# Convolution of four channel tiles as 64 products of 32x32 blocks, and a new order of the work around it

## The chip, the cores and the metric

One Trainium2 chip; the kernel runs on its 8 cores, one batch element each, with no exchange between them. The metric is the device time of the slowest core in microseconds (us). The granted TensorE clock is given as a share of full speed, where 1.00 is 2.4 GHz and 0.50 is 1.2 GHz.

## The reference

```python
proj = x @ w_in                     # 2048 x 1024 by 1024 x 5120
x_m, z_m, q_a, k_a, v_a, z_a, q_c, z_c = _split_cols(proj, IN_SPLITS)
x_conv = jax.nn.silu(_causal_conv(x_m, mlstm_conv_w, mlstm_conv_b))   # 4 taps per channel
q_m = _blockdiag(x_conv, mlstm_wq)
k_m = _blockdiag(x_conv, mlstm_wk)
v_m = _blockdiag(x_m, mlstm_wv)
gates = jnp.concatenate([q_m, k_m, v_m], axis=-1) @ mlstm_w_gates + mlstm_b_gates
...
h = _mlstm_chunkwise(...)
out_m = (h + mlstm_skip * x_conv) * jax.nn.silu(z_m)
out_a = _moba_attention(qa, ka, va) * jax.nn.silu(z_a)       # rotary on q_a, k_a
out_c = _memory_attention(qc, mem, w_mem_kv) * jax.nn.silu(z_c)
mixed = jnp.concatenate([out_m, out_a, out_c], axis=-1) @ w_out
x = _layer_norm(DEEPNORM_ALPHA * x + mixed, ln_g, ln_b)
```

The causal convolution has four taps and works on each of the 1024 mLSTM channels by itself.

## The kernel before

The 2048 tokens are four token tiles of 512 (j = 0 to 3; in the text the first to the fourth), and each mLSTM chunk (i = 0 to 15) is 128 tokens. Channels lie on partitions, 128 to a channel tile (c). A projection tile ("pj", lines 670 to 676) is eight matmuls of 128x512 with weights of 128x128, in four steps of two; ScalarE (ACT) or VectorE (DVE) then empties its PSUM bank. The convolution of one channel tile (line 687) is four matmuls, one per tap: a diagonal 128x128 matrix of tap weights (`DIAG`, line 1391) by the tile of x_m shifted by the tap. ACT takes the sum out through SiLU (line 969).

One list, `make_plan`, sets the order on every engine: each engine walks it and does its own part of each event. The first half (0 to about 345 us) weaves a main list, the mLSTM chunks ("S", "num", "D", "U", "tr"), with a fill list of projections, one fill per token tile. Plan costs such as 4 * MM only steer the weave. Names of the fill: "xm", "zm" mLSTM x and z; "k", "v" attention keys and values; "km", "vm" keys and values of the memory tokens; "q", "qc" queries. "conv" is the convolution, "gate" the gate products (lines 698 and 699, 64 in all per token tile, which wait until all eight convolved tiles of the token tile are out of PSUM), "gl" their logarithms on ACT (985, 987), "cum" the cumulated gates (708) that wait for these. "trv" and "tra" are the rotary angles on DVE and ACT. "halo" copies three columns to the next token tile.

Loads are part of the same order. Weights of 1 MB lie in three slots, and a load ("ldw") is issued by GpSimd (POOL, line 1451) once PE has finished the slot's last tile; "ldx" loads x of a token tile, "ldm" the memory tokens, "castwo" converts a part of w_out in DRAM, and all of these share POOL's queue. POOL also adds the two halves of each rotated key or query (line 1491, after three DVE operations in lines 1146 to 1148 for which one pair of buffers exists), copies the state to bf16 (1497) and forms the gated output (1504, two per head after each "tr"). "spill" writes the gated output of a token tile back from SyncE's queue.

PSUM has eight banks. A use takes the bank whose last use ended longest ago in the list:

```python
for u in begins:
    BANK[u] = min((b for b in range(8) if b not in going), key=lambda b: ended[b])
    going.add(BANK[u])
```

Of the kernel before, what the change touches and what calls it, by code (L numbers as in the profile page):

```python
# [6 lines left out]
F32 = mybir.dt.float32  # L7
# [6 lines left out]
P = 128  # L14
# [99 lines left out]
def make_plan():  # L114
# [31 lines left out]
    def xs(j, cs, convs=()):  # L146

        ev = []
        for c in cs:
            ev += tile("xm", c, j)  # L150
            ev += [(4 * MM, ("conv", k, j)) for k in convs if k == c - 1]
        return ev + [(4 * MM, ("conv", k, j)) for k in convs if k >= cs[-1]]
# [22 lines left out]

    def with_angles(ev, js):

        steps = [s for j in js for s in [("trv", j, k) for k in range(4)] + [("tra", j)]]
        n = len(ev) // len(steps)
        out = []  # L180
        for k, s in enumerate(steps):
            out += ev[k * n:(k + 1) * n] + [(0, s)]
        return out + ev[len(steps) * n:]
# [5 lines left out]
    def convs(cs):  # L189
        return [(4 * MM, ("conv", c, 0)) for c in cs]  # L190

    first = [(0, ("M",))] + quarters(range(4), (0, 1)) + quarters(range(4), (2, 3))
    first += quarters(range(4, 8), (0, 1)) + [(0, ("gw",))] + convs(range(4))
    first += quarters(range(4, 8), (2, 3)) + convs(range(4, 8))
    first += [(0, ("pos0",)), (0, ("halo", 1))]
    first += tile("xm", 0, 1)
    conv1 = [(4 * MM, ("conv", c, 1)) for c in range(3)]
    plan += [e for _, e in first + gates(0, [tile("xm", 1, 1), tile("xm", 2, 1) + conv1[0:2], tile("xm", 3, 1) + conv1[2:3]])]
# [154 lines left out]
def build_nc(counts):  # L353
# [36 lines left out]
    with ExitStack() as es:  # L390
# [78 lines left out]
        DIAG = view(195632, [P, 8, 4, P])  # L469
# [68 lines left out]
        sl128 = [slice(i * P, (i + 1) * P) for i in range(16)]  # L538
        TWO_PI = 2.0 * np.pi
# [53 lines left out]
        def uses(ev):  # L593
# [22 lines left out]
            if kind in ("ot", "conv", "cum", "U", "S", "num", "tr", "sg", "sT"):  # L616
                return [ev], [ev]
# [20 lines left out]
        with nc.Block() as block:  # L638
            @block.tensor
            def _(pe):  # L640
# [79 lines left out]
                def unit(i, u):  # L720
# [6 lines left out]
                    for k in range(4):  # L727
# [3 lines left out]
                        elif u < 4:  # L731
                            mm = pe.matmul(ps[b][:, sl128[k]], XM[j % 2][:, c, 3 + ci * P:3 + (ci + 1) * P], WVB[:, c, :], start=True, stop=True)
# [188 lines left out]
            def _(act):  # L921
# [153 lines left out]
                for ev in PLAN:  # L1075
# [5 lines left out]
                    elif kind == "conv":  # L1081
# [27 lines left out]
            def _(dve):  # L1109
# [280 lines left out]
                for c in range(8):  # L1390
# [344 lines left out]
```

## Time and profile before

| | us |
|---|---|
| median of 3 runs (lowest to highest) | 670.33 (669.57 to 670.59) |
| the profiled execution | 669.63 |
| its span on the slowest core (662.0 to 668.1 over the cores) | 668.1 |
| PE busy | 620.4 (93%) |
| DVE busy | 419.2 (63%) |
| ACT busy | 349.7 (52%) |
| POOL busy | 162.0 (24%) |

The profiled execution takes 1.5 us more than the span of its slowest core, which is core 6; all rows are of this core. Busy time of PE counts a matmul until its modelled end, so matmuls that follow each other closely overlap: a 128x512 one is shown with 379 ns, and 16 in a row start within 3.46 us.

### The profile page before, as it was taken

To read this page: it belongs to the slowest core of one execution; us is meant where nothing else is said; L and a number is where in the kernel's file an instruction comes from. 1 tells how busy PE (TensorE), PEld (TensorE's weight loads), DVE (VectorE), ACT (ScalarE), POOL (GpSimd) and SP (SyncE) were. 2 spreads that over 40 slices of the span, in tenths; PEclk is the share of its full clock that TensorE was granted. 3 is DMA by queue.
4 is the path that set the end of the run, shared out by engine and by line. 5 is a ranking of instruction groups with operands and counts; after the bars stand their busy time and mean duration, and the time that the engine had idled before them with its cause. 6 is when DMAs were issued, how large, how long until landed. Compare 5 with 4: busy or idle time off the path is not lost.

```text
span 668.1 us, 14026 instructions; the slowest of 8 cores (662.0 to 668.1 us)
## 1 busy us (share of the span) xinstructions
PE 620.4 (93%) x4336; PEld 347.9 (52%) x4416; DVE 419.2 (63%) x972; ACT 349.7 (52%) x670; POOL 162.0 (24%) x201
## 2 busy tenths in 40 slices
PE   3999999899899999997897998999999999999995
PEld 2455556455555565653443554554455555555542
DVE  5216557897668667986467668867443647343576
ACT  0466448375769775632256754441666455566400
POOL 8002123474125323773127110024000000000000
PEclk9999999999999999997899999999999999999998
DMA  9955639369987477689934999325401223111322
GB/s 111 169 83 66 109 36 139 40 76 177 120 139 102 127 94 98 85 140 186 187 43 112 268 231 179 124 92 95 64 1 64 98 94 127 65 64 65 127 95 95
DMA packets 44328, 73.25 MB, mean 110 GB/s; under 512 B 2528, under 2 KB 34400, under 8 KB 42720
## 3 DMA queue, kind: packets, MB, share of 16 engines
q0 software_dynamic: 34464, 36.18, 41.5%
q1 hardware_dynamic: 9792, 36.16, 16.2%
q8 instruction: 39, 0.64, 0.4%
q14 instruction: 33, 0.27, 0.1%
HBM read 93.83 MB, written 18.87 MB: 169 GB/s over the span
## 4 chain that ended last, share of the span: by engine, by line
PE 76%; DVE 6%; DMA 6%; issue 5%; ACT 4%; POOL 1%; DVEq 0%; ACTq 0%; POOLq 0%
PE ps L676 25%; PE ps L881 15%; PE ps L670 8%; PE ps L834 5%; DMA arena<-xT 4%; PE ps L687 4%; PE ps L798 4%; PE ps L800 3%; DMA arena<-w_in 2%; PE ps L764 2%; PE ps L752 1%; DVE arena L1326 1%; PE ps L846 1%; PE ps L730 1%; PE ps L742 1%
## 5 line engine op out<-in xcount | busy, mean ns | idle before, releaser
L676 PE MATMUL ps<-arena 128*128 128x512 bf16 x863 | 228.5, 384 | 7.8 <-DMA arena<-w_in 3.2
L1051 ACT ACTIVATE arena<-ps 128x512 bf16<-128x512 f32 (+1 forms) x176 | 100.9, 578 | 90.1 <-PE ps L800 36.5
L881 PE MATMUL ps<-arena 128*128 128x512 bf16 x493 | 122.3, 379 | 0.9 <-issue 0.2
L676 PEld LDWEIGHTS ps<-arena 128*128 128x128 bf16 x896 | 82.6, 99 | 63.3 <-issue 10.7
L670 PE MATMUL ps<-arena 128*128 128x512 bf16 x368 | 99.9, 379 | 4.9 <-DMA arena<-w_in 2.9
L881 PEld LDWEIGHTS ps<-arena 128*128 128x128 bf16 x512 | 47.9, 98 | 47.0 <-issue 0.2
L1491 POOL TENSOR_TENSOR arena<-arena 128x512 bf16<-128x512 f32 x32 | 40.6, 1267 | 125.3 <-DVE arena L1148 125.2
L834 PEld LDWEIGHTS ps<-arena 128*128 128x128 bf16 x672 | 51.0, 98 | 34.5 <-issue 1.8
L1249 DVE SCALAR_TENSOR_TENSOR arena<-arena,ps 128x257 f32<-128x257 f32 x120 | 52.5, 480 | 24.4 <-PE ps L752 23.7
L834 PE MATMUL ps<-arena 128*128 128x129 bf16 x672 | 66.6, 220 | 0.9 <-ACT arena L1051 0.8
L1497 POOL CAST arena<-arena 128x514 bf16<-128x514 f32 x60 | 37.3, 624 | 80.5 <-PE ps L764 72.1
L1007 ACT CAST arena<-ps 128x512 bf16<-128x512 f32 x64 | 37.0, 588 | 32.4 <-PE ps L730 23.3
L1355 DVE SCALAR_TENSOR_TENSOR arena<-arena,ps 128x512 f32<-128x512 f32 x32 | 21.9, 685 | 48.4 <-PE ps L881 47.6
L961 ACT CAST arena<-ps 128x512 bf16<-128x512 f32 (+1 forms) x60 | 34.5, 579 | 30.7 <-PE ps L676 24.1
L670 PEld LDWEIGHTS ps<-arena 128*128 128x128 bf16 x384 | 33.9, 97 | 28.9 <-issue 4.6
L798 PE MATMUL ps<-arena 128*128 128x512 bf16 (+1 forms) x121 | 45.0, 372 | 2.7 <-DVE arena L1326 2.7
L1168 DVE SCALAR_TENSOR_TENSOR arena<-arena,ps 128x512 bf16<-128x512 f32 x32 | 21.8, 687 | 37.1 <-ACT arena L940 37.1
L1023 ACT COPY arena<-ps 128x257 f32<-128x257 f32 x64 | 23.8, 371 | 38.4 <-PE ps L764 33.2
L1504 POOL TENSOR_TENSOR arena<-arena 128x512 bf16<-128x512 f32 x32 | 37.1, 1180 | 18.7 <-DVE arena L1297 18.6
L1451 POOL DMA_DIRECT2D arena<-w_in x22 | 19.4, 880 | 79.3 <-PE ps L676 51.7
L1326 DVE SCALAR_TENSOR_TENSOR arena<-ps,arena 128x128 bf16<-128x128 f32 x128 | 36.0, 344 | 1.2
L1239 DVE SCALAR_TENSOR_TENSOR arena<-ps,arena,triT 128x128 bf16<-128x128 f32 x64 | 22.2, 347 | 20.2 <-PE ps L742 20.0
(153 smaller groups left out, 927.3 us busy)
## 6 DMA issues: line engine op xcount, KB each, us to landing
arena<-w_in POOLq DMA_DIRECT2D x18, 1024.0 KB, 13.0
arena<-x SPq DMA_DIRECT2D x16, 512.0 KB, 4.0
arena<-xT POOLq DMA_DIRECT2D x7, 1024.0 KB, 24.9
y<-arena SPq DMA_DIRECT2D x14, 512.0 KB, 2.7
wob_s<-w_out POOLq DMA_DIRECT2D x8, 512.0 KB, 10.4
catm_s<-arena SPq DMA_DIRECT2D x4, 1024.0 KB, 12.3
arena<-wob_s SPq DMA_DIRECT2D x4, 1024.0 KB, 11.4
arena<-catm_s SPq DMA_DIRECT2D x4, 1024.0 KB, 7.1
```

The source lines that it names most:

```text
L670: mm = pe.matmul(ps[b][:], X[j % 2][:, kc, sl128[c]], WR[sl][:, kc, :], start=kc == 0, stop=kc == 7)
L676: mm = pe.matmul(ps[b][:], WR[sl][:, kc, cs], X[xslot(kind, j)[1]][:, kc, :], start=kc == 0, stop=kc == 7)
L798: mm = pe.matmul(ps[b][:, lo:512], KA[:, h, sl128[kc]], qa[:, h, lo:512], start=True, stop=not (selw or own))
L834: mm = pe.matmul(ps[b][:, o:o + 129], E[:, idx % 4, lo + k * P:lo + (k + 1) * P], v, start=quarter % 2 == 0 and (idx, kc) == first, stop=q ...
L881: mm = pe.matmul(ps[b][:], src, WO[:, kc, half * 512:(half + 1) * 512], start=kc == 0, stop=kc == 11)
L1007: act.copy(dst, src).then_inc(*bank.freed(("U", i, u)))
L1051: act.activation(out=E[:, idx % 4, lo:hi], in_=ps[BANK["s", idx]][:, lo:hi], func=AF.Exp, scale=SC128).then_inc(*bank.freed(("s", idx)))
L1249: dve.scalar_tensor_tensor(C32[:, h, dc, 0:257], C32[:, h, dc, 0:257], WX[i // 4 % 2][:, 48 + n:49 + n], ps[BANK["D", i, h, dc]][:, 0:257] ...
L1326: stt = dve.scalar_tensor_tensor(ON[:, g % 2, sl128[quarter]], views[b][:, quarter % 2, 0:128], RD[:, g % 2, quarter:quarter + 1], Z[T][:, ...
L1491: pool.tensor_tensor(dst, RT1, RT2, ALU.add).then_inc(*rot.inc(*key))
L1497: pool.tensor_copy(CBF[:, h, :, 0:257], C32[:, h, :, 0:257]).then_inc(*cbf.inc(i, h))
L1504: pool.tensor_tensor(CATM[j % 2][:, c, :], TG[:, ec, :], CATM[j % 2][:, c, :], ALU.mult).then_inc(*outm.inc(j, h, ec))
```

## The change

Four channel tiles are convolved together. The host reorders the columns of w_in, the tap weights and the v weights, so that channel tile 4g + k of x_m holds, in rows 32r to 32r + 31, what was block k of tile 4g + r. A product then takes 32 rows and 32 columns of the array: rows r, columns k, and its result goes to bank r, partitions of block k. Each tap has 16 such products, four taps make 64, and what leaves PSUM is in the old order of channels. `DIAG` shrinks to 32 columns per tap. The event "conv" now needs four free banks and four emptied x_m tiles; "silu" is an event of its own, one per bank, set between the steps of the next tiles. The values' units (line 732) write their 128 columns in four pieces of 32.

The order changes too: the gate products of the first token tile follow its convolution at once, and two tiles instead of one stand between them and "cum"; in the third and fourth token tile this becomes one and a half. The keys of the third token tile ("k", j = 2) move from the last fill to the one before. x of the fourth token tile is asked for ahead of one weight load. The angles and the z tiles are set around the new convolutions.

```diff
-    def xs(j, cs, convs=()):
-        ev = []
-        for c in cs:
-            ev += tile("xm", c, j)
-            ev += [(4 * MM, ("conv", k, j)) for k in convs if k == c - 1]
-        return ev + [(4 * MM, ("conv", k, j)) for k in convs if k >= cs[-1]]
+    def xs(j, cs):
+        return [e for c in cs for e in tile("xm", c, j)]
+    def conv(g, j, beside):
+        return [(8 * MM, ("conv", g, j))] + [x for k in range(4) for x in [(0, ("silu", 4 * g + k, j))] + beside[2 * k:2 * k + 2]] + beside[8:]
...
+    def asked(ev, n):
+        k = max(k for k, e in enumerate(ev) if e[1][0] == "ldw")
+        return ev[:k] + [(0, ("ldx", n))] + ev[k:]
...
-    def convs(cs):
-        return [(4 * MM, ("conv", c, 0)) for c in cs]
...
     first = [(0, ("M",))] + quarters(range(4), (0, 1)) + quarters(range(4), (2, 3))
-    first += quarters(range(4, 8), (0, 1)) + [(0, ("gw",))] + convs(range(4))
-    first += quarters(range(4, 8), (2, 3)) + convs(range(4, 8))
-    first += [(0, ("pos0",)), (0, ("halo", 1))]
-    first += tile("xm", 0, 1)
-    conv1 = [(4 * MM, ("conv", c, 1)) for c in range(3)]
-    plan += [e for _, e in first + gates(0, [tile("xm", 1, 1), tile("xm", 2, 1) + conv1[0:2], tile("xm", 3, 1) + conv1[2:3]])]
+    first += quarters(range(4, 8), (0, 1)) + [(0, ("gw",))] + conv(0, 0, quarters(range(4, 8), (2, 3)))
+    first += conv(1, 0, []) + [(0, ("pos0",)), (0, ("halo", 1))]
+    plan += [e for _, e in first + gates(0, [xs(1, (0, 1)), xs(1, (2, 3, 4))])]
...
     fills = [
-        with_angles(xs(1, range(4, 8), range(3, 8)), (0,)) + [(0, ("halo", 2))] + with_angles(tiles("zm", 0) + tiles("zm", 1), (1,)) + gates(1, [kv(0, (c,)) for c in (0, 1)]),
-        kv(0, (2, 3)) + [(0, ("ldx", 2))] + kv(1, range(4)) + [(0, ("ldx", 3))] + with_angles(xs(2, range(8), range(8)), (2,))
-        + [(0, ("halo", 3))] + gates(2, [tile("xm", c, 3) for c in range(4)]),
-        xs(3, range(4, 8)) + with_angles(tiles("zm", 2), (3,)) + [(4 * MM, ("conv", c, 3)) for c in range(8)] + half_tiles("zm", 0, 3)
-        + gates(3, [tile("zm", c, 3) for c in range(4, 8)]),
-        [(0, ("ldm",))] + kv(2, range(4)) + [(0, ("ldx", 4))] + tiles("km", 0) + tile("k", 0, 3) + tile("k", 1, 3) + tile("v", 0, 3) + tile("k", 2, 3) + tile("k", 3, 3)
+        with_angles(conv(0, 1, xs(1, range(5, 8))) + tile("zm", 0, 0) + conv(1, 1, tiles("zm", 0)[4:]), (0,)) + [(0, ("halo", 2))] + with_angles(tiles("zm", 1), (1,)) + gates(1, [kv(0, (c,)) for c in (0, 1)]),
+        kv(0, (2, 3)) + [(0, ("ldx", 2))] + asked(kv(1, range(4)), 3) + with_angles(xs(2, range(5)) + conv(0, 2, xs(2, range(5, 8))), (2,))
+        + [(0, ("halo", 3))] + xs(3, (0,)) + conv(1, 2, xs(3, (1,))) + gates(2, [xs(3, (2,)) + xs(3, (3,))[0:2], xs(3, (3,))[2:], xs(3, (4,))]),
+        xs(3, range(5, 8)) + with_angles(tiles("zm", 2), (3,)) + tiles("k", 2) + conv(0, 3, tile("zm", 0, 3) + tile("zm", 1, 3)) + conv(1, 3, half_tiles("zm", 0, 3)[8:])
+        + gates(3, [tile("zm", 4, 3) + tile("zm", 5, 3)[0:2], tile("zm", 5, 3)[2:], tile("zm", 6, 3), tile("zm", 7, 3)]),
+        [(0, ("ldm",))] + tiles("v", 2) + [(0, ("ldx", 4))] + tiles("km", 0) + tile("k", 0, 3) + tile("k", 1, 3) + tile("v", 0, 3) + tile("k", 2, 3) + tile("k", 3, 3)
         + [(0, ("trl", 0))] + tile("v", 1, 3) + tile("v", 2, 3) + tile("v", 3, 3) + [(0, ("ldx", 5))] + tiles("q", 0) + tiles("vm", 0)
         + [(0, ("trl", 1))] + tiles("qc", 0) + [(0, ("ldwo", 1)), (0, ("castwo", 7))]
         + queries(1, range(4), range(4)) + [(0, ("trl", 2))]]
...
-                def conv(c, j):
-                    b = BANK["conv", c, j]
-                    w.wait_ge(*dw[c])
+                def conv(g, j):
+                    w.wait_ge(*dw[g])
                     w.wait_ge(*(halo[j] if j else pads["xm"]))
-                    w.wait_ge(*bank.is_free(("xm", c, j)))
-                    acquire(b, ("conv", c, j))
+                    for c in range(4 * g, 4 * g + 4):
+                        w.wait_ge(*bank.is_free(("xm", c, j)))
+                    for r in range(4):
+                        acquire(BANK["conv", 4 * g + r, j], ("conv", 4 * g + r, j))
                     for tap in range(4):
-                        mm = pe.matmul(ps[b][:], DIAG[:, c, tap, :], XM[j % 2][:, c, tap:tap + 512], start=tap == 0, stop=tap == 3)
-                    mm.then_inc(*bank.filled(("conv", c, j)))
+                        for k in range(4):
+                            for r in range(4):
+                                rows, cols, c = sl32[r], sl32[k], 4 * g + k
+                                mm = pe.matmul(ps[BANK["conv", 4 * g + r, j]][cols, :], DIAG[rows, c, tap, :], XM[j % 2][rows, c, tap:tap + 512], start=tap == 0, stop=tap == 3)
+                                if tap == 3 and k == 3:
+                                    mm.then_inc(*bank.filled(("conv", 4 * g + r, j)))
...
-                            mm = pe.matmul(ps[b][:, sl128[k]], XM[j % 2][:, c, 3 + ci * P:3 + (ci + 1) * P], WVB[:, c, :], start=True, stop=True)
+                            mm = pe.matmul(ps[b][:].rearrange("p (r c i) -> p c r i", r=4, c=4)[:, k], XM[j % 2][:, c, 3 + ci * P:3 + (ci + 1) * P], WVB[:, c, :].rearrange("p (r i) -> p r i", r=4), start=True, stop=True)
...
-                    elif kind == "conv":
+                    elif kind == "silu":
...
-                for c in range(8):
-                    dve.tensor_tensor(DIAG[:, c, :, :], ident[:].unsqueeze(1).to_broadcast([P, 4, P]), convw[:, c, :].unsqueeze(2).to_broadcast([P, 4, P]), ALU.mult).then_inc(*dw.inc(c))
+                dve.tensor_reduce(ID32, ident[:].rearrange("p (r k) -> p k r", r=4), AX.X, ALU.add).then_inc(*dw.inc("id"))
+                w.wait_ge(*dw["id"])
+                for g in range(2):
+                    dve.tensor_tensor(DIAG[:, 4 * g:4 * g + 4].rearrange("p c t k -> p (c t) k"), ID32.unsqueeze(1).to_broadcast([P, 16, 32]), convw[:, 4 * g:4 * g + 4, :].rearrange("p c t -> p (c t)").unsqueeze(2).to_broadcast([P, 16, 32]), ALU.mult).then_inc(*dw.inc(g))
```

On PE, from its first instruction to the first gate product. Before:

```order
L717 MATMUL ps<-arena 128x128 x8
L676 MATMUL ps<-arena 128x512 x48
L687 MATMUL ps<-arena 128x512 x16
L676 MATMUL ps<-arena 128x512 x16
L687 MATMUL ps<-arena 128x512 x16
L676 MATMUL ps<-arena 128x512 x8
L698 MATMUL ps<-arena 128x8
```

The change (line 695 is the new convolution, 680 the projection, 707 and 708 the gate products):

```order
L726 MATMUL ps<-arena 128x128 x8
L680 MATMUL ps<-arena 128x512 x48
L695 MATMUL ps<-arena 32x512 x64
L680 MATMUL ps<-arena 128x512 x16
L695 MATMUL ps<-arena 32x512 x64
L707 MATMUL ps<-arena 128x8
L708 MATMUL ps<-arena 128x8
```

Eight 128x512 products that stood between the second convolution and the gates are gone from there.

On ACT, the same stretch (961 and 970 empty an x_m tile; 969 and 978 are SiLU; 985 and 994 begin the gate logarithms). Before:

```order
L961 CAST arena<-ps 128x512 x3
L969 ACTIVATE arena<-ps,convb_s 128x512 x4
L961 CAST arena<-ps 128x512 x3
L969 ACTIVATE arena<-ps,convb_s 128x512 x4
L961 CAST arena<-ps 128x512
L985 ACTIVATE arena<-arena 128x16
L987 ACTIVATE arena<-arena,one 128x16
L961 CAST arena<-ps 128x512
```

The change:

```order
L970 CAST arena<-ps 128x512 x3
L978 ACTIVATE arena<-ps,convb_s 128x512
L970 CAST arena<-ps 128x512
L978 ACTIVATE arena<-ps,convb_s 128x512
L970 CAST arena<-ps 128x512
L978 ACTIVATE arena<-ps,convb_s 128x512
L970 CAST arena<-ps 128x512
L978 ACTIVATE arena<-ps,convb_s 128x512 x5
L994 ACTIVATE arena<-arena 128x16
L996 ACTIVATE arena<-arena,one 128x16
L970 CAST arena<-ps 128x512 x2
L1004 ACTIVATE arena<-arena 128x64
```

The first four SiLU alternate with x_m tiles, and the last four stand directly ahead of the gate logarithms.

On POOL, from the load of the memory keys' weights to the next load of weights. Before:

```order
L1451 DMA arena<-w_kv 128x8x512
L1451 DMA arena<-memT 128x8x256
L1568 MEMSET arena 128x8x2
L1491 TENSOR_TENSOR arena<-arena 128x512
L1497 CAST arena<-arena 128x2x257
L1491 TENSOR_TENSOR arena<-arena 128x512
L1497 CAST arena<-arena 128x2x257
L1491 TENSOR_TENSOR arena<-arena 128x512
L1497 CAST arena<-arena 128x2x257
L1491 TENSOR_TENSOR arena<-arena 128x512
L1497 CAST arena<-arena 128x2x257
L1451 DMA arena<-xT 128x8x512
```

The change (1462 is the load, 1502 the rotation's sum, 1508 the state copy, 1515 the gated output):

```order
L1462 DMA arena<-w_kv 128x8x512
L1462 DMA arena<-memT 128x8x256
L1579 MEMSET arena 128x8x2
L1508 CAST arena<-arena 128x2x257 x2
L1462 DMA arena<-xT 128x8x512
L1508 CAST arena<-arena 128x2x257
L1462 DMA arena<-w_in 128x8x512
```

Four rotations of keys are gone from between the loads of the memory tokens and of x.

Further on POOL, from the load of the memory values' weights (w_kv). Before:

```order
L1451 DMA arena<-w_kv 128x8x512
L1491 TENSOR_TENSOR arena<-arena 128x512
L1497 CAST arena<-arena 128x2x257
L1504 TENSOR_TENSOR arena<-arena 128x512 x2
L1451 DMA arena<-w_in 128x8x512
L1451 DMA arena<-xT 128x8x512
L1491 TENSOR_TENSOR arena<-arena 128x512
```

The change:

```order
L1462 DMA arena<-w_kv 128x8x512
L1502 TENSOR_TENSOR arena<-arena 128x512
L1508 CAST arena<-arena 128x2x257
L1515 TENSOR_TENSOR arena<-arena 128x512 x2
L1462 DMA arena<-w_in 128x8x512
L1462 DMA arena<-xT 128x8x512
L1508 CAST arena<-arena 128x2x257
L1502 TENSOR_TENSOR arena<-arena 128x512
L1515 TENSOR_TENSOR arena<-arena 128x512 x2
```

The last gated output of the third token tile, after which SyncE writes that tile back, is now behind the load of x.

## Rows read from the trace of the kernel before

**Rows 1.** The page, parts 1 and 2: busy time; granted TensorE clock in 40 slices.

```profile
PE 620.4 (93%) x4336; PEld 347.9 (52%) x4416; DVE 419.2 (63%) x972; ACT 349.7 (52%) x670; POOL 162.0 (24%) x201
...
PEclk9999999999999999997899999999999999999998
```

**Rows 2.** The page, part 4: the chain that ended last, shares by engine.

```profile
PE 76%; DVE 6%; DMA 6%; issue 5%; ACT 4%; POOL 1%; DVEq 0%; ACTq 0%; POOLq 0%
```

**Rows 3.** Waits of PE, whole span: us in total, times, longest.

```profile
PE ps L674 <- DMA arena<-w_kv: 4.4, 1, 4.4
...
PE ps L708 <- ACT arena L987: 3.1, 3, 1.1
...
PE ps L676 <- DMA arena<-xT: 2.8, 1, 2.8
...
PE ps L698 <- ACT arena L969: 0.6, 1, 0.6
```

**Rows 4.** The chain in order of time, 26 to 39 us: start, us, what.

```profile
27.34 3.46 PE ps L687 x16
```

**Rows 5.** Timeline, gate products: start us, us, engine, line; 24 products between these.

```profile
39.32 0.17 PE L699 MATMUL ps<-arena 128*128 128x8 bf16 x1
...
39.92 0.17 PE L699 MATMUL ps<-arena 128*128 128x8 bf16 x1
```

**Rows 6.** Timeline of ScalarE (ACT), 26 to 48 us; idle time before in brackets.

```profile
31.77 0.59 ACT L961 CAST arena<-ps 128x512 bf16<-128x512 f32 x1 [0.17 <-PE ps L676]
...
37.83 0.69 ACT L969 ACTIVATE arena<-ps,convb_s 128x512 bf16<-128x512 f32 x1 [0.18 <-PE ps L687]
...
41.73 1.28 ACT L985 ACT_TABLE_LOAD   x1 [1.60 <-DVE arena L1202]
```

**Rows 7.** Stretches: busy us per engine, granted clock, DMA share, GB/s.

```profile
200.00:220.00 20.00, 19.84 (x147) 11.85 (x148) 15.46 (x33) 18.28 (x36) 11.37 (x13) 1.00 0.70 90
...
300.00:320.00 20.00, 15.18 (x80) 7.58 (x79) 12.07 (x27) 5.24 (x10) 6.43 (x7) 0.83 1.09 204
320.00:340.00 20.00, 17.11 (x87) 8.47 (x88) 10.95 (x22) 7.68 (x15) 4.34 (x5) 0.91 0.77 119
```

**Rows 8.** Timeline of PE at five places.

```profile
159.36 1.03 PE L676 MATMUL ps<-arena 128*128 128x512 bf16 x4
...
252.06 0.27 PE L742 MATMUL ps<-arena 128*128 128x128 bf16 x2
...
269.92 0.82 PE L672 MATMUL ps<-arena 128*128 128x256 bf16 x6
...
307.03 1.86 PE L674 MATMUL ps<-arena 128*128 128x512 bf16 x4 [4.35 <-DMA arena<-w_kv]
...
326.00 0.59 PE L676 MATMUL ps<-arena 128*128 128x512 bf16 x2 [2.78 <-DMA arena<-xT]
```

**Rows 9.** Timeline of GpSimd (POOL): five loads as issued.

```profile
146.17 0.95 POOL L1451 DMA_DIRECT2D arena<-w_in  x1
...
254.01 0.89 POOL L1451 DMA_DIRECT2D arena<-memT  x1
...
290.34 0.94 POOL L1451 DMA_DIRECT2D arena<-w_kv  x1
...
295.32 0.94 POOL L1451 DMA_DIRECT2D arena<-w_in  x1
296.25 0.88 POOL L1451 DMA_DIRECT2D arena<-xT  x1
```

**Rows 10.** The same five loads: size, us from issue to landing.

```profile
arena<-w_in POOLq DMA_DIRECT2D x1, 1024.0 KB, 11.5
...
arena<-memT POOLq DMA_DIRECT2D x1, 512.0 KB, 12.7
...
arena<-w_kv POOLq DMA_DIRECT2D x1, 1024.0 KB, 16.4
...
arena<-w_in POOLq DMA_DIRECT2D x1, 1024.0 KB, 18.5
...
arena<-xT POOLq DMA_DIRECT2D x1, 1024.0 KB, 29.5
```

**Rows 11.** Line groups of VectorE (DVE): busy us, mean ns.

```profile
L1249 DVE SCALAR_TENSOR_TENSOR arena<-arena,ps 128x257 f32<-128x257 f32 x120 | 52.5, 480 | 24.4 <-PE ps L752 23.7 <-issue 0.3
...
L1147 DVE TENSOR_TENSOR arena<-ps,arena 64x512 f32<-64x512 f32 x32 | 22.2, 692 | 0.4
```

More of the change, by code:

```diff
@@ L468, in build_nc @@
         WQK, _, WVB = [view(189488 + 2048 * s_, [P, 8, P]) for s_ in range(3)]
-        DIAG = view(195632, [P, 8, 4, P])
+        DIAG = view(195632, [P, 8, 4, 32])
+        ID32 = view(197680, [P, 32], F32)
         o = 203824
@@ L538, in build_nc @@
         sl128 = [slice(i * P, (i + 1) * P) for i in range(16)]
+        sl32 = [slice(32 * r, 32 * r + 32) for r in range(4)]
         TWO_PI = 2.0 * np.pi
@@ L615, in uses @@
                 return own if a[0] == HEADS[g][0] else [], own if a[0] == HEADS[g][-1] else []
-            if kind in ("ot", "conv", "cum", "U", "S", "num", "tr", "sg", "sT"):
+            if kind == "conv":
+                return [("conv", 4 * a[0] + k, a[1]) for k in range(4)], []
+            if kind == "silu":
+                return [], [("conv",) + a]
+            if kind in ("ot", "cum", "U", "S", "num", "tr", "sg", "sT"):
                 return [ev], [ev]
@@ L1683, in build, with _turned @@
     return build_nc(counts)
+def _turned(a, axis):
+    a = np.asarray(a, dtype=np.float32)
+    s = a.shape
+    return np.swapaxes(a.reshape(s[:axis] + (2, 4, 4, s[axis] // 32) + s[axis + 1:]), axis + 1, axis + 2).reshape(s)
 def _prep_shared(inp):
@@ L1688, in _prep_shared @@
     sh = {}
-    sh["w_in"] = np.ascontiguousarray(inp["w_in"], dtype=f)
+    w_in = np.asarray(inp["w_in"], dtype=f)
+    sh["w_in"] = np.ascontiguousarray(np.concatenate([_turned(w_in[:, 0:1024], 1), w_in[:, 1024:]], axis=1))
     sh["w_kv"] = np.ascontiguousarray(inp["w_mem_kv"], dtype=f)
     sh["w_out"] = np.ascontiguousarray(inp["w_out"], dtype=f)
-    sh["convw"] = np.ascontiguousarray(np.asarray(inp["mlstm_conv_w"], dtype=f).T.reshape(8, P, 4).transpose(1, 0, 2))
+    sh["convw"] = np.ascontiguousarray(_turned(inp["mlstm_conv_w"], 1).T.reshape(8, P, 4).transpose(1, 0, 2))
     sh["convb"] = np.ascontiguousarray(np.asarray(inp["mlstm_conv_b"], dtype=f).reshape(8, P).T)
@@ L1696, in blocks, with turned @@
         return np.asarray(w, dtype=f).reshape(8, 32, 4, 4)
-    rows = [blocks(inp[k]).transpose(0, 1, 3, 2) for k in ("mlstm_wq", "mlstm_wk")] + [blocks(inp[k]) for k in ("mlstm_wv", "mlstm_wq", "mlstm_wk")]
+    def turned(w):
+        return _turned(w, 0).reshape(8, 32, 4, 4)
+    rows = [blocks(inp[k]).transpose(0, 1, 3, 2) for k in ("mlstm_wq", "mlstm_wk")] + [turned(inp["mlstm_wv"])] + [blocks(inp[k]) for k in ("mlstm_wq", "mlstm_wk")]
     sh["w_bd"] = np.ascontiguousarray(np.stack([r.reshape(8, P, 4).transpose(1, 0, 2).reshape(P, 32) for r in rows], axis=1))
-    by_block = np.asarray(inp["mlstm_w_gates"], dtype=f).reshape(24, 32, 32).transpose(1, 0, 2)
+    w_gates = np.asarray(inp["mlstm_w_gates"], dtype=f)
+    w_gates = np.concatenate([w_gates[0:2048], _turned(w_gates[2048:3072], 0)])
+    by_block = w_gates.reshape(24, 32, 32).transpose(1, 0, 2)
     sh["wg"] = np.ascontiguousarray(np.repeat(by_block, 4, axis=0))
```

## The prediction

> **What bounds the kernel now.** I read the busy times first: PE is busy for 93% of the span and gets its full clock nearly everywhere [rows 1]. Then the chain that ended last: 76% of it is PE, and DVE, DMA and ACT have 4 to 6% each [rows 2]. So a product less on PE is time less, unless PE then meets a wait. The third view is therefore PE's waits: in the first half they are few and nearly all on loads and on the gates' logarithms [rows 3]. The fourth is the timeline around the loads, since each is issued when PE has passed a place in the order: whoever shortens PE's work between a load's release and its use takes cover from the load. Half of this change does just that, so the sum has two long columns. It is made against the profiled execution, 669.63, which is 0.70 below the median of 670.33.
>
> **The products.** A convolution of four channel tiles took 3.46 us for 16 matmuls, 0.216 each [rows 4]. Now it is 64 pairs of a weight load and a product. No row shows 32x32 products. The nearest are the gate products, each with its own weights: 24 of them start within 0.60 us, 25 ns each [rows 5], so 64 need 1.60 us to be started. If all sixteen blocks stream at once, each block streams only 4 x 0.216 = 0.86, so the start is the limit. Where the form of the products changes I let the array run empty, once on each side: a matmul's tail, 0.38 - 0.216 = 0.16 us (four in a row are shown with 1.03 [rows 8]). That gives 1.60 + 0.32 = 1.92 us and saves 1.54 a group. Bounds: 1.60 without the tails; 3.78 if only four of them run at a time (64 / 4 x 0.216 + 0.32). I take 1.92, since the gate rows have the same number of weight loads and products. The Trainium skill ("TensorE: Matmul & The Clock Gate", Part 3) reports a speedup of 10.6 for one pack of sixteen 32x32 tiles with 512 columns and gives 660 ns for it; four such packs end to end would be 2.64 us, an estimate from that page, and the later groups would then save 4.9 us instead of 9.2.
>
> Six groups belong to the second to fourth token tile: 6 x 1.54 = **9.2 us gained** (11.2 down to a loss of 1.9).
>
> **The first token tile** has two groups, and ACT takes most of it back. SiLU takes 0.69 us and an x_m tile 0.59, each starting 0.18 after PE [rows 6]. The first group now starts at about 27.2 and ends at 29.1; the sixteen products behind it end at 32.6; but ACT alternates three SiLU and three x_m tiles, 3.84 us, and is through at about 33.5: PE waits 0.9. The second group ends at 35.4, and the gate products need all four SiLU behind it: 0.18 + 4 x 0.69 = 3.0 us with nothing on PE. Before, eight products stood there. Two groups save 3.1, the wait before the cumulated gates (1.0 of the 3.1 us in three waits [rows 3]) goes because two tiles cover it, and 3.9 come back: **0.2 gained**. In the third and fourth token tile the extra half tile and the earlier angles remove the same wait: **2.0 gained**. In the third the last SiLU stand close to the gates; where PE waited 0.6 [rows 3] I add **0.4 lost**. The smaller `DIAG` on DVE and the strided writes of the values' units I take as nothing: the first lies under the wait for the first weights, the second has the same columns.
>
> **The loads, where cover goes.** (a) Memory tokens. Before, PE ended the z tiles at 252.06 and used the memory keys at 269.92 [rows 8], with eight tiles of keys and values between. The load of the memory tokens was issued at 254.01 and took 12.7 [rows 9, 10]: it landed at 266.7, 3.2 us early. Now four tiles are left (the four keys are gone, 4 x 8 x 0.216 = 6.9, and with them some 2 us of chunk work that is woven in). PE arrives at about 261.0: a wait of **5.7 us**. The issue itself does not move, and what precedes it on POOL is no longer. After a wait of 4.35 the granted clock of 300 to 320 was 0.83, 3.4 us lost; after 2.78 it was 0.91 [rows 7, 8], 1.8 lost. I add **2.6** here (0 to 3.4).
> (b) Second half of the x_m weights of the third token tile: issued at 146.17, landed after 11.5, used at 159.36 [rows 8 to 10], margin 1.7. Three convolutions that stood between release and use (2.6) and 0.9 of chunk work are gone: **1.8 lost** (0 to 4). x of the fourth token tile loses cover too, but is now ahead of a 1 MB load: nothing.
> (c) The other way round, memory values and x for the second query tile. Before: issued 290.34, 295.32 and 296.25, landed after 16.4, 18.5 and 29.5 [rows 9, 10]. From 300 to 320 the DMA engines were full [rows 7], and the store of the third token tile's gated output ran beside the first load. PE waited 4.35 and 2.78 [rows 3, 8] and paid 5.2 in clock [rows 7], 12.3 in all. Now this store is released after the x load, so the values' weights should land in some 12 us, in time. x still needs three loads of 1 MB one after the other, 7 us each (the last two landed 7 and 12 apart), and the store: it lands some 31 us after the first issue where PE has some 25 of work. That is a wait of 6 and a clock loss of 1.8: **4.5 gained** (0 to 9).
>
> **Banks and keys.** Four of eight PSUM banks are taken at once, so what is woven in reuses a bank after a third or half of the distance. Nine times a bank is wanted less than 1.2 us of PE work after its last use, where a DVE state update alone is 0.48 [rows 11]; a wait of 0.3 each gives 2.5. The four keys of the third token tile now follow each other, 4 x 3 x 0.69 = 8.3 us of DVE [rows 11] in a stretch where it had 15.5 of 20 busy [rows 7], and PE's bank waits sit just behind it. I take **2.5 lost** for both (0.5 to 8).
>
> **Sum.** Gained 9.2 + 0.2 + 2.0 + 4.5 = 15.9; lost 0.4 + 5.7 + 2.6 + 1.8 + 2.5 = 13.0. Net 2.9 off: 666.7 against 669.63, or 667.4 against the median; I say 667.5. The second half of the program has the same order as before and stays as it is.
>
> **Rivals.** *Only four at a time* (slower). Products on the same 32 rows run one after the other: 16 to each row band, 16 x 0.216 = 3.46 us, with the tails 3.78. Then the six groups lose 1.9, the first token tile loses 3.5, and all waits stay: 1.9 + 3.5 + 13.0 - 2.0 - 4.5 = 11.9, so 682.2. It decides from 2.3 us a group upward (1.92 + 2.9 / 8). Against it: sixteen blocks have sixteen sets of weights and results in separate banks or partitions. For it: no row shows two products side by side. The Trainium skill ("TensorE: Matmul & The Clock Gate", Part 3) says that a weight load overlaps running products only if its row group differs; here every fifth product comes back to the same rows after 0.1 us, so by that rule this rival holds. I give it 0.12, since the same part's packed measurement speaks the other way.
> *DVE falls behind.* The keys in a row and the short banks cost 7.5 rather than 2.5: 672.4 (669 to 676). For it: 8.3 us of rotations come upon some 7 us of PE work. 0.25.
> *The waits hide each other.* Without tails (2.6 more), with banks at 0.5, no wait at (b) and a tail gain of 7: 8.9 more off, 658.5. 0.13.
> The forecast, 663 to 672, has 0.50.
>
> **Numbers.** A measurement of this kernel tells 0.2%, 1.3 us, from no change. Of the forecast's 0.50, 0.38 lie below 669.0, 0.09 within, 0.03 above; of DVE's 0.25, 0.01, 0.05 and 0.19; the four-at-a-time case is all slower, the last all faster. Faster 0.52, same 0.14, slower 0.34. The range 657 to 680 leaves out the four-at-a-time case and little of the others.
>
> **What would show it.** The 64 products within 2 us of each other's first start: right; 3.5 or more: the first rival. A wait of some 3 us ahead of the first gate products, on SiLU. A wait of 4 to 7 us on the memory tokens or their weights near 245, with a lower clock behind it; if it isn't there, the result is below 660. One wait on x instead of two near 300. PE's waits on DVE in the stretch after the four keys: over 4 us would be the second rival. The forecast is wrong if the products start slower than the gate products, or if loads land otherwise than from the same place in the order before.

## The result and the profile after

| | before | after |
|---|---|---|
| median (lowest to highest), 4 runs each | 670.13 (669.57 to 670.59) | 680.31 (679.16 to 681.14) |
| ratio, 95% interval | | 1.0149 (1.0131 to 1.0168) |
| profiled execution; its slowest core | 669.63; core 6, 668.1 | 680.86; core 5, 678.5 |

The change costs 10.2 us, where I had forecast a gain of 2.8. In some executions of any kernel here the cores of one die run at a lower clock and take longer; ratios and means leave these out. The page of the changed kernel (busy time; clock in 40 slices; shares of the chain), which answers to [rows 1, 2]:

```profile
PE 616.6 (91%) x4800; PEld 343.6 (51%) x4800; DVE 417.2 (61%) x967; ACT 348.4 (51%) x670; POOL 161.5 (24%) x201
...
PEclk9879999998899989799999999999999999999998
...
PE 71%; DMA 9%; DVE 8%; issue 5%; ACT 4%; POOL 1%; DVEq 0%; ACTq 0%; POOLq 0%
```

PE's share of the chain fell from 76 to 71%, DMA and DVE took it, and the clock has new dents, all in the first half. Timeline of PE on core 5, the place of [rows 4]:

```profile
28.82 1.14 PE L695 MATMUL ps<-arena 32*32 32x512 bf16 x64
29.89 3.63 PE L680 MATMUL ps<-arena 128*128 128x512 bf16 x16
```

64 products hold PE for 29.89 - 28.82 = 1.07 us; 16 large ones held it for 3.46. Eight groups save 8 x 2.39 = 19.1, more than any of my bounds. So everything else in the change costs 29. The two terms that I had taken as nothing were nothing: the strided writes of the values' units take 219 ns each (line 741) where they took 219 to 222 (line 732), and PE's first wait, which covers the smaller `DIAG`, is 7.4 us in both. The cores view (span, mean granted clock) of before, cores 5 and 6, and then of after:

```profile
core 5: 662.0 us, clock 0.990
core 6: 668.1 us, clock 0.990
```

```profile
core 5: 678.5 us, clock 0.968
core 6: 677.2 us, clock 0.976
```

A mean clock of c over a span s loses s x (1 - c). That is an upper estimate, since a low clock costs nothing while PE waits. With PE's waits added up over the whole span:

| us | core 6 | core 5 |
|---|---|---|
| products | 19.1 gained | 19.1 gained |
| PE's waits | 36.4 to 56.8: 20.4 lost | 31.2 to 54.3: 23.1 lost |
| clock | 6.7 to 16.3: 9.6 lost | 6.6 to 21.7: 15.1 lost |
| sum | 10.9 lost | 19.1 lost |
| measured | 9.1 lost | 16.5 lost |

The books close within 3 us, and they err to the side of that estimate. PE's waits on core 5 (us in total, times, longest), to be held against [rows 3]:

```profile
PE ps L680 <- DMA arena<-w_in: 7.0, 2, 4.4
PE ps L707 <- ACT arena L978: 5.9, 2, 3.2
PE ps L676 <- DMA arena<-memT: 5.6, 1, 5.6
PE ps L695 <- DVE arena L1258: 4.1, 1, 4.1
...
PE ps L743 <- DVE arena L1157: 2.3, 2, 1.8
PE ps L680 <- DMA arena<-xT: 2.0, 1, 2.0
PE ps L761 <- DVE arena L1236: 1.4, 1, 1.4
...
PE ps L695 <- DVE arena L1163: 1.2, 1, 1.2
```

The waits for the cumulated gates and for the memory values' weights are gone, as forecast. New are the waits on SiLU ahead of the gate products (L707; 0.6 before), the memory tokens, the fourth token tile's first convolution on a bank that DVE holds (L695), and a tail of bank waits of 1 to 2 us. The clock behind them, in stretches of core 5 (length; busy us of PE, PEld, DVE, ACT, POOL with counts; granted clock; DMA share; GB/s):

```profile
36.00:44.00 8.00, 5.54 (x74) 3.08 (x75) 0.39 (x4) 4.29 (x8) 0.00 (x0) 0.65 0.72 121
178.00:188.00 10.00, 6.67 (x84) 4.36 (x85) 2.99 (x12) 5.79 (x11) 0.87 (x2) 0.69 0.60 114
234.00:244.00 10.00, 7.28 (x89) 3.67 (x90) 7.91 (x18) 2.33 (x5) 3.85 (x5) 0.66 0.36 54
...
280.00:288.00 8.00, 5.34 (x30) 3.90 (x31) 1.90 (x6) 0.75 (x2) 0.61 (x1) 0.57 1.02 156
```

They lie at the first gates, the third gates, the fourth token tile's convolution and the memory tokens. Each holds 5.6 to 6.9 us at half clock (8.00 x 0.35 / 0.5 for the first); before, on core 6, only stretches behind load waits near 300 and 320 were [rows 7]. A page that shows one core hides one more thing: in the profiled execution four cores (1, 3, 5, 6) stand at 675.5 to 678.5 and four at 666.6 to 671.3. Their waits on the memory tokens are 7.8, 8.3, 5.6 and 7.2 against 4.2, 4.6, 3.2 and 3.4. Which four cores they are differs from execution to execution (in the next it is 1, 3, 5 and 7). The metric is the slowest core, so it counts loads that land late.

Why DVE is late at L695 is seen in its timeline on core 5, where the keys of the third token tile are rotated (idle before in brackets):

```profile
230.31 0.68 DVE L1157 TENSOR_TENSOR arena<-ps,arena 64x512 f32<-64x512 f32 x1
231.02 0.35 DVE L1248 SCALAR_TENSOR_TENSOR arena<-ps,arena,triT 128x128 bf16<-128x128 f32 x1
232.57 0.69 DVE L1155 TENSOR_TENSOR arena<-ps,arena 128x512 f32<-128x512 f32 x1 [1.20 <-POOL arena L1502]
...
235.40 0.88 DVE L1258 SCALAR_TENSOR_TENSOR arena<-arena,ps 128x257 f32<-128x257 f32 x2
```

The next key may not begin before POOL has added up the last one (one pair of buffers), so DVE idles 1.20 and then works off three operations and statistics before the state update that frees the bank. PE starts its convolution at 236.03, 4.07 late:

```profile
236.03 1.72 PE L695 MATMUL ps<-arena 32*32 32x512 bf16 x64 [4.07 <-DVE arena L1258]
```

### The profile page after: what moved, and what is told of

It reads as the page before. It is cut to its first block, busy times and chain, and to the rows that moved or that the text cites. A ratio compares the mean times of both kernels' runs of the same rounds, so it can differ in the third digit from the quotient of the medians.

```text
span 678.5 us, 14866 instructions; the slowest of 8 cores (666.6 to 678.5 us)
## 1 busy us (share of the span) xinstructions
PE 616.6 (91%) x4800; PEld 343.6 (51%) x4800; DVE 417.2 (61%) x967; ACT 348.4 (51%) x670; POOL 161.5 (24%) x201
## 4 chain that ended last, share of the span: by engine, by line
PE 71%; DMA 9%; DVE 8%; issue 5%; ACT 4%; POOL 1%; DVEq 0%; ACTq 0%; POOLq 0%
PE ps L680 24%; PE ps L890 15%; PE ps L674 7%; PE ps L843 5%; PE ps L807 4%; DMA arena<-xT 4%; DMA arena<-w_in 4%; PE ps L809 2%; DMA arena<-memT 2%; PE ps L761 2%; PE ps L773 1%; PE ps L695 1%; DVE arena L1157 1%; ACT arena L1052 1%; DVE arena L1156 1%
## 5 line engine op out<-in xcount | busy, mean ns | idle before, releaser
L680 PE MATMUL ps<-arena 128*128 128x512 bf16 x896 | 242.0, 391 | 10.1 <-DMA arena<-w_in 7.0
L890 PE MATMUL ps<-arena 128*128 128x512 bf16 x512 | 125.4, 379 | 0.0
L674 PE MATMUL ps<-arena 128*128 128x512 bf16 x384 | 103.3, 379 | 1.1 <-DVE arena L1248 0.9
L807 PE MATMUL ps<-arena 128*128 128x512 bf16 (+1 forms) x128 | 47.7, 372 | 2.7 <-DVE arena L1335 2.7
L1515 POOL TENSOR_TENSOR arena<-arena 128x512 bf16<-128x512 f32 x32 | 36.9, 1175 | 19.6 <-DVE arena L1306 19.5
```

The lines of the kernel that those rows point to most:

```text
L674: mm = pe.matmul(ps[b][:], X[j % 2][:, kc, sl128[c]], WR[sl][:, kc, :], start=kc == 0, stop=kc == 7)
L680: mm = pe.matmul(ps[b][:], WR[sl][:, kc, cs], X[xslot(kind, j)[1]][:, kc, :], start=kc == 0, stop=kc == 7)
L807: mm = pe.matmul(ps[b][:, lo:512], KA[:, h, sl128[kc]], qa[:, h, lo:512], start=True, stop=not (selw or own))
L890: mm = pe.matmul(ps[b][:], src, WO[:, kc, half * 512:(half + 1) * 512], start=kc == 0, stop=kc == 11)
L1515: pool.tensor_tensor(CATM[j % 2][:, c, :], TG[:, ec, :], CATM[j % 2][:, c, :], ALU.mult).then_inc(*outm.inc(j, h, ec))
```

## The experiments

Ratios are against the kernel before, run beside each experiment on the same chip. Its own median was 670.13 beside the changed kernel and 671.1 to 671.9 beside the experiments. So a difference in us from the changed kernel, taken here between medians, is unsure by 1 to 2 us; worked out from the ratios instead it changes by up to 2.3.

**The two halves apart.** The new order with the old convolution:

```diff
-                    for tap in range(4):
-                        for k in range(4):
-                            for r in range(4):
+                    for c in range(4 * g, 4 * g + 4):
+                        for tap in range(4):
+                            mm = pe.matmul(ps[BANK["conv", c, j]][:], DIAG[:, c, tap, :], XM[j % 2][:, c, tap:tap + 512], ...)
```

> The new order with the old convolution: an event still takes four banks and four x_m tiles, but does 4 x 4 products of 128x128 diagonal matrices, with channels where they were before the change. Theory: against the changed kernel each of eight groups costs 2.4 us more, 19, of which some 2 to 4 come back, since the longer groups cover part of the waits on memory tokens, w_in and SiLU (the first of the four sums of a group is ready earlier): 692 to 698. Rival (the small products bring the low clock, so the gain of 19 was mostly given back in clock): 680 to 686.

The host's order of channels and the full `DIAG` go back as well. Measured: 695.80, ratio 1.0365 (1.0339 to 1.0391), the theory's case. The order, together with taking four banks and four tiles at once, costs 25.7 us (24.5 by the ratio), and the products give 15.5 of it back. The small products do not bring the low clock, since the clock behind the third gates and the fourth convolution is low here too.

The products in the old order (the second fill shown; the others likewise):

```diff
+        kv(0, (2, 3)) + [(0, ("ldx", 2))] + kv(1, range(4)) + [(0, ("ldx", 3))] + with_angles(xs(2, range(5)) + conv(0, 2, xs(2, range(5, 8))) + conv(1, 2, []), (2,))
+        + [(0, ("halo", 3))] + gates(2, [tile("xm", c, 3) for c in range(4)]),
```

> The 64 products in the order of the kernel before: each group stands where the last of its four convolutions stood, and gates, angles, keys and x stay where they were before the change. Theory: against the kernel before, 8 groups save 2.4 us each, 19; the four SiLU of a group now come in a row ahead of the gate products of the first and third token tile, 1.3 and 3.0 of wait, with 3.4 of clock for the second, and the loads lose some cover: 657 to 662. Rival (the groups of four banks are what costs, whatever the order): 668 or more.

Measured: 673.44, ratio 1.0026 (1.0005 to 1.0047), the rival. PE's waits on core 6 rise from 36.4 to 46.4: 4.5 on an x_m tile still in PSUM ahead of a convolution, 4.0 on SiLU ahead of gate products, 2.3 on gate logarithms. A group wants four tiles and four banks at one point, and gives four SiLU at one point. Counted against the products, this splits the 29 us that the rest of the change costs: the products' 19.1 and the 1.7 by which this version is slower (0.0026 x 670) make 20.8 that come with the groups of four whatever the order, and the other 8 come with the new order. Some new order was needed; this kernel's was not it.

**A price for 64 products.** Each of them issued twice:

```diff
-                    for tap in range(4):
+                    for n in range(8):
+                        tap = n % 4
```

> The changed kernel with each of the 64 products of a group issued twice; the second pass writes the same values again. It prices 64 products by themselves. By the row of the changed kernel (next product 1.07 us after the first start) eight groups add 8 x 0.86 to 8 x 1.07, 6.9 to 8.6: 686 to 689, less where a wait follows anyway (first and third gate products wait on SiLU, which starts later by as much, so nothing is hidden there). By the prediction's price, 1.60 without tails, 12.8: 693. Rival, the records show the start only and the array works on: 3.46 a group, 27.7: 705 or more.

Measured: 700.65, ratio 1.0423 (1.0363 to 1.0482), 20 above the changed kernel, outside all three. The timeline of PE on core 5 shows why:

```profile
27.10 2.00 PE L696 MATMUL ps<-arena 32*32 32x512 bf16 x128
29.03 3.63 PE L680 MATMUL ps<-arena 128*128 128x512 bf16 x16
34.01 1.99 PE L696 MATMUL ps<-arena 32*32 32x512 bf16 x127 [1.35 <-DVE arena L1164]
40.73 0.60 PE L696 MATMUL ps<-arena 32*32 32x512 bf16 x1 [4.73 <-issue]
```

128 products take 1.93 us, so the second 64 cost 0.86, which is four taps x 0.216: all sixteen blocks run side by side, and the other 0.21 of 1.07 is the change of form, once for both sides. That part is as the row of after said. But in the second group PE stands 4.73 us before the last product with nothing to wait for ("issue"). Such pauses add up to 6.3 to 13.0 us on the eight cores, and the total is no price for 64 products. What they are stands in the last section.

**Three undoings of the order.** The keys back in the last fill:

```diff
-        ... + tiles("k", 2) + conv(0, 3, ...
+        ... + conv(0, 3, ...
-        [(0, ("ldm",))] + tiles("v", 2) + ...
+        [(0, ("ldm",))] + kv(2, range(4)) + ...
```

> The four keys of the third token tile go back into the last fill, beside their values; the rest is the changed kernel. Theory (new waits, each with a low clock behind it): the wait of 4.1 us of the fourth token tile's first convolution on VectorE goes, the wait on the memory tokens (5.6 on core 5, 7.2 on core 6) goes, and with them 6.8 us at half clock after each, 3.4 lost twice: 16.5 off. Some of the wait on w_kv and x near 300 comes back, 3 to 7: 667 to 671. Rival (the four keys are PE and VectorE work that has to be done anyway, the waits only move): 677 to 682.

Measured: 675.37, ratio 1.0055 (1.0034 to 1.0077): 4.9 off, where I expected 9 to 13, and outside both. Both waits are gone, but others came: on core 6 w_kv 3.7, and 5.2 on ACT, explained below.

The gate products later:

```diff
+    first += xs(1, (0,))
-    plan += [e for _, e in first + gates(0, [xs(1, (0, 1)), xs(1, (2, 3, 4))])]
+    plan += [e for _, e in first + gates(0, [xs(1, (1, 2)), xs(1, (3, 4))])]
-        ... xs(3, (0,)) + conv(1, 2, xs(3, (1,))) + gates(2, ...
+        ... conv(1, 2, xs(3, (0, 1))) + gates(2, ...
```

> One tile of x_m stands between the last convolution and the gate products of the first token tile, as before the change, and two whole tiles instead of one in the third; the rest is the changed kernel. Theory: the two waits on SiLU (2.7 and 3.2 us) go, and the 6.8 us at half clock behind each on the slowest core, 3.4 lost twice: 12 off, about 668. Rival (the wait moves to the cumulated gates, and the clock falls for another reason, such as the form of the products): 677 to 681.

Measured: 678.21, ratio 1.0083 (1.0055 to 1.0110), in the rival's band, though not for its reason: the waits on SiLU are gone on all cores (0.5 us is left on one), and the low clock behind both gates on six of eight. The mean over all cores and runs fell from 671.3 to 666.3, but the time of the slowest core by 2 only. The cores drift apart: in the profiled execution the slowest (core 1, 675.7) waits 14.4 us on loads and loses 19.6 to the clock, the fastest (core 4, 656.0) 7.7 and 5.2.

Both together:

> Keys of the third token tile in the last fill and the gate products later, together. Theory: 16.5 and 12 off, 3 to 7 back at the loads near 300: 655 to 660, under both kernels. Rival: no better than the better of the two alone, about 668, since the waits stand in for each other.

(The two edits above in one kernel.) Measured: 667.67, ratio 0.9946 (0.9923 to 0.9968): 12.6 off and below the kernel before; the rival's figure, though not its reason, since this is far better than the better of the two alone. The 12.6 are more than 4.9 and 2.1 added, but by the ratios it is 13.6 against 6.3 and 4.4, which is no excess that the intervals can tell. What is left on core 6 stands in the timeline of ACT:

```profile
214.55 1.27 ACT L979 ACTIVATE arena<-ps,convb_s 128x512 bf16<-128x512 f32 x2
223.53 0.60 ACT L941 ACTIVATE arena<-ps 128x512 bf16<-128x512 f32 x1 [7.71 <-DMA catm_s<-arena]
```

ACT may not write z of the fourth token tile before the store of the second one's gated output has left the same buffer. It idles 7.71 us, and PE 5.22. With the four keys ahead of it this wait is not there, so they had covered that store. So I divided them, two before and inside the convolution, two between the values:

```diff
-        ... + tiles("k", 2) + conv(0, 3, tile("zm", 0, 3) + ...
+        ... + tile("k", 0, 2) + conv(0, 3, tile("k", 1, 2) + tile("zm", 0, 3) + ...
-        [(0, ("ldm",))] + tiles("v", 2) + ...
+        [(0, ("ldm",))] + tile("v", 0, 2) + tile("k", 2, 2) + tile("v", 1, 2) + tile("k", 3, 2) + ...
```

> Gate products later as in gates_later, and the keys of the third token tile divided: two stay between the z tiles and inside the fourth token tile's first convolution, two go into the last fill between the values. Theory: with all four keys back, the z tiles of the fourth token tile stood some 9 us earlier and ScalarE waited 5.2 for the store of the second token tile's gated output, from the buffer that they go into; two keys give 4.4 of that back and keep VectorE from falling behind: 3 to 6 under both_back's 667.7, 661 to 665. Rival (the memory tokens' wait comes back and takes it): 667 to 670.

Measured: 664.45, ratio 0.9910 (0.9883 to 0.9938), inside the expectation. This version beats both kernels; that it also beats the one with all four keys back (0.9946) is not shown, as the intervals overlap.

**The loads.** The memory tokens asked for two tiles earlier:

```diff
-        + gates(3, [..., tile("zm", 6, 3), tile("zm", 7, 3)]),
+        + gates(3, [..., [(0, ("ldm",))] + tile("zm", 6, 3), tile("zm", 7, 3)]),
```

> The changed kernel with the load of the memory tokens issued two z tiles earlier, ahead of the load of the memory keys' weights instead of behind it; nothing else moves. Theory: the wait on the memory tokens (5.6 us on core 5, 7.2 on core 6) shrinks to what the weights leave, 0 to 3, and the half clock behind it (3.4 lost) goes: 3 to 8 off, 672 to 677. Rival (the two loads share the DMA engines, so that the weights land as late as the tokens did before): 679 to 682.

Measured: 675.97, ratio 1.0071 (1.0045 to 1.0097): 4.3 off, the theory's case. On core 5 a wait of 3.4 on the memory keys' weights (w_kv) stands where 5.6 stood.

> keys_split and mem_early together. Theory: in keys_split the wait on the memory tokens was 2.1 on core 5 and, with the weights, 2.2 on core 6; 0 to 3 off 664.4: 661 to 664. Rival (the next load, x or w_in, takes the place): 664 to 667.

Both edits in one kernel. Measured: 666.23, ratio 0.9937 (0.9908 to 0.9965), in the rival's band, but the interval overlaps that of keys_split: no gain that can be told. With two keys back between the values, the memory tokens have most of their cover again (they cost PE 2.2 us at most on any core of keys_split), so there was little left to win.

> keys_split with x of the fourth token tile asked for behind the x_m weights again, as before the change. Theory (the x load of 1 MB ahead of them is what makes PE wait 2.6 us for those weights on core 5 near 157, not the cover that the convolutions gave): 1.5 to 4 off: 660 to 663. Rival (the prediction's reading: cover is what is missing, and x must be early): 664 to 667, with a wait on x near 165 in its place.

The edit puts ("ldx", 3) behind kv(1) again. Measured: 667.34, ratio 0.9958 (0.9930 to 0.9986). My theory fell, and the rival's band is missed by 0.3: on core 5 PE waits 3.1 for x in this stretch and still 1.8 for the weights, where it was 2.5. So x had to be early. That the 1.8 left are missing cover is the reading that remains; no run put the cover back.

**The clock.** Extra products under four waits (the edit at the gates is shown; the other two places are the fourth token tile's first convolution and the memory keys):

```diff
+                def extra(b, n):
+                    for _ in range(n):
+                        pe.matmul(ps[b][:], ident[:], DIAG[:, 0:4].rearrange("p c t k -> p (c t k)"), start=True, stop=True)
...
+                        acquire(b, ("gate", j))
+                        if j in (0, 2):
+                            extra(b, 12)
```

> The changed kernel, with extra products whose results are thrown away, put under four of PE's waits: 12 of 128x512 ahead of the first and the third gate products, 17 ahead of the fourth token tile's first convolution, 14 ahead of the memory keys, each into a bank that the next real products take. They fill 2.6 to 3.7 us of each wait, so the waits end no earlier and the order is the same. Theory (PE's idle time is what the clock falls after): the 6.8 us at half clock behind each of the four places go, 3.4 each or up to 13.6 on core 5, 8 to 13 off: 667 to 672. Rival (the clock falls for the form of the products, 32x32 blocks and gate products of 8 columns, or for the load): 679 to 682.

Measured: 678.72, ratio 1.0128 (1.0086 to 1.0171), next to the rival's time. The clock did mostly what the theory said. Core 5, the stretches of three of the four places:

```profile
36.00:44.00 8.00, 8.00 (x103) 4.89 (x102) 0.83 (x8) 4.43 (x10) 0.00 (x0) 1.00 0.73 111
176.00:186.00 10.00, 10.00 (x113) 6.85 (x110) 7.26 (x26) 8.71 (x18) 3.37 (x5) 1.00 0.57 83
228.00:240.00 12.00, 10.03 (x159) 5.66 (x139) 7.88 (x20) 7.69 (x15) 3.06 (x4) 1.00 0.24 35
```

Full clock in all three, where it was 0.65 to 0.69; behind the first gates it is full on all eight cores. At the fourth place a wait was left, and the clock still fell, for about half as long:

```profile
274.00:278.00 4.00, 2.98 (x15) 2.15 (x16) 0.36 (x2) 0.38 (x1) 0.61 (x1) 0.57 1.19 191
```

So at these three places neither the form of the real products nor the loads alone had brought the low clock. But the memory tokens' wait on core 5 is 5.2 beside 3.0 us of extra products, 8.2 where it had been 5.6, and x waits 3.6 where it had been 2.0. The mean over all cores and runs fell by 2.5 (671.3 to 668.8), the slowest core by 1.6, inside the intervals. By s x (1 - c) the clock gave back 14.3 us on core 5 (21.7 to 7.4), and its span fell by 6.2: PE's earlier arrival at loads which do not land earlier took 4.2, and the rest is not accounted for.

The same with narrow products, ahead of the two gates only:

```diff
-                        pe.matmul(ps[b][:], ident[:], DIAG[:, 0:4]..., start=True, stop=True)
+                        pe.matmul(ps[b][:, 0:8], ident[:], ident[:, 0:8], start=True, stop=True)
```

> Ahead of the first and the third gate products of the changed kernel PE makes 96 extra products of 8 columns (results thrown away), 25 ns each, 2.4 us: the waits are filled as in the run with wide extra products, but the array moves 8 columns in 25 ns instead of 512 in 216. Only these two of the four places. Theory (the clock falls after little work of any kind, idle or narrow): the low clock behind both gates stays, 6.8 us at half clock, and nothing is won: 679 to 682. Rival (idle alone lets it fall): no low clock behind the two gates, 3 to 6 off: 674 to 677.

Measured: 686.40, ratio 1.0232 (1.0203 to 1.0260), 6 above the changed kernel and outside both. PE on core 5 and its stretch behind that:

```profile
34.50 2.65 PE L654 MATMUL ps<-ident 128*128 128x8 bf16 x96
```

```profile
36.00:39.00 3.00, 2.01 (x70) 1.89 (x68) 0.00 (x0) 1.08 (x2) 0.00 (x0) 0.50 1.10 148
```

The clock is at half level from 36 on, while these products still follow each other without a pause until 37.1. On five of the eight cores it fell while the narrow products ran, on the other three only in the pause that follows them; behind the wide products it fell on none. So "idle" is too narrow a word for the cause. The extra time is of the kind met in the doubled products: on core 5 pauses of 2.9 and 3.5 us with "issue" as their cause. It makes the total useless as a test of the clock.

## Why the prediction was wrong

**Products.** Right in direction, mis-sized: 1.07 us a group, not 1.92. I took 25 ns per start and a full tail on each side. The 64 starts need 0.86, and the form's change costs 0.21 in all. The eight groups were to give 12.3 and gave 19.1; without these 6.8 us, which I did not foresee, the time would have been near 687. That it came within 0.4 us of my range is luck. The rival "only four at a time" (3.78 a group) is refuted, though its 682.2 came near; a total is no proof of a mechanism.

**The bank and key term failed most.** It stood at 2.5 with 8 as its upper bound. Measured, from the waits of before and after: of 20.4 more on core 6, 4.0 are loads (13.3 to 17.3), 2.2 the gates (3.1 + 0.6 to 5.9), and 1.2 stand ahead of the first token tile's second group, where the prediction had 0.9. That leaves 13.0: 4.1 at the convolution behind the four keys, and 8.9 in small waits on DVE, ACT and issue. On core 5 it is 23.1 less 8.4 (6.2 to 14.6), 2.2 and 1.2, so 11.3. The term is 11.3 to 13.0. I had taken 0.3 for each of nine short distances, and had counted neither POOL's sum, on which DVE waits between two keys, nor that a convolution now waits for the last of four banks and four tiles, not for one. The second rival, "DVE falls behind", named the right place and was too small as well.

**The clock term failed.** I charged 2.6 once, behind the memory tokens, where 8.00 x 0.43 = 3.4 were lost, and took 3.4 back near 300. Measured over the span, as an upper estimate: 9.6 and 15.1 more lost than before. The rows I used, [rows 7, 8], said that a wait of 2.78 is followed by a low clock; my own sum held a new wait of 3.0 ahead of the first gates and gave it none. For each new wait of some 3 us its clock must stand beside it. How much of this the time would give back is another matter: with three of the four low stretches gone it was 1.6 us.

**The third gates failed:** 0.4 added to 0.6, 3.21 measured. One tile stands between the last convolution and the gates, with four SiLU to pass. I applied that working to the first token tile (3.0 forecast, 2.66 measured on cores 5 and 6) and not to the third. The 0.9 ahead of the first token tile's second group was 1.16, and what ended it was DVE's copy of the last x_m tile (line 1163), not ACT. The three waits on core 5, as PE's timeline shows them:

```profile
34.67 1.13 PE L695 MATMUL ps<-arena 32*32 32x512 bf16 x64 [1.16 <-DVE arena L1163]
38.46 0.17 PE L707 MATMUL ps<-arena 128*128 128x8 bf16 x1 [2.66 <-ACT arena L978]
...
180.28 0.17 PE L707 MATMUL ps<-arena 128*128 128x8 bf16 x1 [3.21 <-ACT arena L978]
```

**Loads.** (a) held step by step: the load was issued at 269.82 and PE wanted it at 277.08, 7.3 us later (7.0 forecast), it took 12.6 (12.7), and PE waited 5.6 on core 5 and 7.2 on core 6 (5.7); over the eight cores it is 3.2 to 8.3. (b) was 1.8 forecast, 2.63 on core 5 at 156.91. (c) held and was better than forecast: no wait for the memory values' weights on any core, and at most 3.9 for x, where I had said 6. The waits for the cumulated gates went as said.

**The range** had its lower half from gains that hide each other. Its upper end, 680, is about what the upper bounds of the single losses give together (0.8 for the clock, 2.2 and 4.5 for the loads, 5.5 for banks and keys, on top of 667.5), and two of these were too low; the slowest of eight cores gets the late loads too, which no row of one core shows.

## What to carry to other kernels

When a tightly woven kernel gets a cheaper step, list what the step did besides computing: how many banks it took at once, how its results were spread over the next engine's time, and which loads and stores it covered. Here the order and the groups of four cost 25.7 and the step gave 15.5; moving two tiles and two keys turned 10.2 lost into 6.7 gained. Charge every new wait of PE of some 3 us about twice, once for itself and once for the clock (2.66 and 3.4 behind the first gates), but do not expect all of it back when the clock stays up. Test a new order part by part, and the parts together: two undoings of 4.9 and 2.1 made 12.6.

## What the runs showed of the hardware

Sixteen 32x32 blocks, each with its own weights, rows and columns, run side by side at no loss: 64 products of 512 columns in 0.86 us, and 0.21 once for going to this form and back.
```profile
q8 instruction: 1, 0.02, 5.8%
```

It ran from 38.32 to 39.24, and PE went on at 40.73, 1.49 later. In all 42 pauses PE goes on 1.2 to 1.9 us after such a packet has ended, though there are only some 45 of them in a whole span. The changed kernel itself has one such pause of 1.05 us on core 5, inside the third gate products, 1.38 after its packet. In the pause of 4.73 the DMA engines were full (share 0.99); whether that makes the instructions late, or their dense use alone, no run tests. The Trainium skill ("Runtime: NRT & Kernel Launch", Instruction fetch mechanics) calls the crossing of a 16 KiB block mostly hidden; in these two runs it was not.
